# Placing the high and low part of each hidden chunk side by side in one buffer

**Trace summary.** The page is one execution under the profiler, slowest core; times in us unless marked ns, Lnnn a source line. Parts: engine busy times, 40 slices in busy tenths (PEclk is TensorE's granted clock), DMA queues, the critical chain, the costliest instruction groups (busy, mean ns, idle before and its releaser), DMA issues.

```text
span 3864.6 us, 73434 instructions
## 1 busy us (share of the span) xinstructions
PE 3543.4 (92%) x27694; PEld 3385.4 (88%) x27694; DVE 2634.8 (68%) x4333; ACT 1678.4 (43%) x2936; POOL 174.1 (5%) x240
## 2 busy tenths in 40 slices
PE   0799999992789999999999999999988999999998
PEld 0798888892689999999999999889855999999998
DVE  7886433589977878787887878652247576677554
ACT  0542111541254545444454545552226465555443
POOL 0000000002600000000000000000000000000000
PEclk8899999996899999999999999999989999999999
DMA  9887773550378677777778686632210445555554
GB/s 411 332 327 258 286 275 139 175 175 33 130 262 303 243 295 254 292 262 285 270 266 295 253 312 248 234 120 98 103 60 1 153 171 190 194 195 192 166 181 147
DMA packets 130105, 829.57 MB, mean 215 GB/s; under 512 B 12832, under 2 KB 29344, under 8 KB 38816
## 3 DMA queue, kind: packets, MB, share of 16 engines
q1 hardware_dynamic: 88416, 619.20, 44.6%
q0 software_dynamic: 24768, 189.80, 13.1%
q10 hardware_dynamic: 16640, 16.78, 1.3%
HBM read 806.86 MB, written 18.87 MB: 214 GB/s over the span
## 4 chain that ended last, share of the span: by engine, by line
PE 78%; issue 7%; DVE 7%; DMA 5%; ACT 1%; DVEq 0%; SPq 0%; POOL 0%; ACTq 0%; POOLq 0%
PE ps L962 21%; PE ps L963 21%; PE ps L964 21%; PE ps L937 6%; DMA arena<-in_ada 2%; DMA ring<-in_peer_down 2%; PE ps L1024 1%; PE ps L1026 1%; PE ps L1027 1%; DMA ada<-in_ada 1%; DVE arena L1655 1%; PE ps L995 1%; DVE arena L1656 1%; PE ps L1283 1%; DVE ring_low L1432 0%
## 5 line engine op out<-in xcount | busy, mean ns | idle before, releaser
L526 ACT ACTIVATE w_parts<-ring 128x512 fp32r<-128x512 f32 x1352 | 836.0, 631 | 1010.9 <-PE ps L964 744.3
L964 PE MATMUL ps<-x_high,ring_low 128*128 128x256 f32 (+1 forms) x4448 | 1253.5, 282 | 0.0
L1432 DVE TENSOR_TENSOR ring_low<-ring,w_parts 128x512 fp32r<-128x512 f32 x1352 | 875.6, 688 | 447.7 <-ACT w_parts L526 430.5
L962 PE MATMUL ps<-x_high,w_parts 128*128 128x256 f32 (+1 forms) x3040 | 866.4, 285 | 96.4 <-DVE ring_low L1432 78.8
L963 PE MATMUL ps<-x_low,w_parts 128*128 128x256 f32 (+1 forms) x3040 | 863.7, 284 | 0.0
L964 PEld LDWEIGHTS ps<-x_high,ring_low 128*128 128x128 f32 x4448 | 839.7, 189 | 7.8
L962 PEld LDWEIGHTS ps<-x_high,w_parts 128*128 128x128 f32 x3040 | 574.9, 189 | 107.0 <-DVE ring_low L1432 80.2
L963 PEld LDWEIGHTS ps<-x_low,w_parts 128*128 128x128 f32 x3040 | 574.8, 189 | 8.2
L962 PE MATMUL ps<-at_high,w_parts 128*128 128x256 f32 x2048 | 567.9, 277 | 0.0
L964 PE MATMUL ps<-at_high,ring_low 128*128 128x256 f32 x2048 | 565.4, 276 | 0.0
L963 PE MATMUL ps<-at_low,w_parts 128*128 128x256 f32 x2048 | 565.4, 276 | 0.0
(11 more groups left out here) (222 smaller groups left out, 5295.4 us busy)
## 6 DMA issues: line engine op xcount, KB each, us to landing
ada<-in_ada POOLq DMA_DIRECT2D x160, 1024.0 KB, 7.2
ring<-in_peer_down SPq DMA_DIRECT2D x128, 1024.0 KB, 5.1
ring<-in_peer_up SPq DMA_DIRECT2D x128, 1024.0 KB, 5.4
ring<-in_w_in SPq DMA_DIRECT2D x102, 1024.0 KB, 6.2
ring<-in_w_up SPq DMA_DIRECT2D x88, 1024.0 KB, 4.8
ring<-in_w_down SPq DMA_DIRECT2D x64, 704.0 KB, 4.1
arena<-in_ada SPq DMA_DIRECT2D x32, 1024.0 KB, 19.6
ring<-in_w_out SPq DMA_DIRECT2D x16, 1024.0 KB, 4.9
```

The costliest lines, as they stand in the source:

```text
L526: return nc.scalar.activation(*a, **k)
L962: mm(to, w_high, high(k), start=(k == 0), stop=False)
L964: ins = mm(to, w_low, high(k), start=False, stop=(k == k_all - 1))
L1432: vv.tensor_tensor(ring_low[:, slot, cols], ring[:, slot, cols], parts[:, m, 0:w].bitcast(F32), ALU.subtract).then_inc(lo_ready, 1)
```

**Old kernel.**

| what | value |
|---|---|
| measured time, median of 3 | 3873.75 us (3872.88 to 3873.92) |
| the profiled execution, time | 3866.33 us |
| its span | 3864.6 us |
| mean granted TensorE clock | 0.966 |
| PE busy | 3543.4 us, 92% of the span, 27694 matmuls |
| VectorE busy | 2634.8 us, 68% |
| ScalarE busy | 1678.4 us, 43% |
| chain that ended last | PE 78%, issue 7%, VectorE 7%, DMA 5% |

**Task.**

```python
def _conv_ffn(h, w_up, conv_w, conv_b, w_down):
    g, u = jnp.split(h @ w_up, 2, axis=-1)       # D_FF = 5632
    T = g.shape[1]
    pad = CONV_W // 2                            # CONV_W = 3
    gp = jnp.pad(g, ((0, 0), (pad, pad), (0, 0)))
    g = sum(gp[:, j:j + T] * conv_w[j] for j in range(CONV_W)) + conv_b
    return (jax.nn.silu(g) * u) @ w_down
```

**Modification.** One buffer holds, for each of the 44 chunks, the high part and right behind it the low part. It lies where the high parts began and takes 88 KB; the weight pieces move from KB 76 to KB 120 of the area. The weight pieces are used by the up and the down stage. No instruction is added, dropped or reordered.

```diff
-        HH, HL = split_room("hidden_high", 32, FF, T), split_room("hidden_low", 92 + 2 * APART, FF, T)
-        WF = split_room("w_parts_ff", 76 + APART, DEEP, PB * P)
+        hidden_both = split_room("hidden", 32, FF, 2, T)
+        HH, HL = hidden_both[:, :, 0, :], hidden_both[:, :, 1, :]
+        WF = split_room("w_parts_ff", 120 + APART, DEEP, PB * P)
```

**Predicted.** TensorE was taken to bound both feed-forward stages. A down-stage saving of 12.7 to 14.4 us, with half or nothing also possible and 25 us lost in the up stage as the risk, led to 3862 us, range 3857 to 3877.

**After the run.** The kernel needs nearly the same time, 0.35% less.

The kernel now takes 3858.22 us (median of six, 3855.45 to 3867.88); the kernel before, run beside it, 3873.32 us. The ratio is 0.9965, 95% interval 0.9952 to 0.9978: faster by 0.35%, which is 13.6 us, and the interval leaves 5 us either way (the two medians lie 15.1 us apart). The stage itself is read from the traces, more closely than that.

What follows compares the result with a forecast made beforehand.

Steps and rivals of the forecast that it cites:

- its sum: Down stage: 2112 matmuls save 6.0 to 6.8 ns each at the up stage's pace, 12.7 to 14.4 us.
- What bounds the stage: Both feed-forward stages: TensorE busy for all of each window; addresses it reads, not waits or clock, make the down stage slow.
- That split: Down stage: half of the 12.7 to 14.4 us saving possible if only the distance or only the offset counts.
- the pace of the down stage: Down stage: one matmul each 119.0 to 119.8 ns, against 113.0 ns in the up stage.
- The way to the other side: Up stage: moved weight pieces bring slow pace, 4224 matmuls cost 25 us more, down gains 13; about 3886 us; slower: 0.12.

**Why the prediction was right, and where its terms were off.**

The forecast was 3862 us in a range of 3857 to 3877; measured were 3858.22 us, near the low end, as the saving was larger than its sum had it.

**What bounds the stage: right.** The forecast took TensorE as the bound in both feed-forward stages and the addresses that it reads as the cause of a slow down stage, by excluding waits and the clock. TensorE is busy for all of every window there before and after, at a granted clock of 1.00, and no instruction changed. In the down stage of the kernel before a matmul started every 120.9 ns, in the up stage, with the same shape, every 113.3; after, the down stage has the up stage's pace. The tail, from the down stage's first matmul to the end of the span, took 274.8 us before and 258.8 us after.

**The main cause: the low parts lay 128 bytes off a multiple of 256 bytes,** counted from the start of the area, while the high parts lay on one. With the low parts alone moved by 896 bytes, to a whole KB from the high parts, and everything else as before, the kernel took 3858.46 us against 3872.22, ratio 0.9964 (0.9950 to 0.9978), and the tail was 258.8 us: the whole effect of the change, whose ratio is 0.9965. With 256 bytes in place of 128 the tail was 258.8 us as well. With 128 bytes put between high and low parts that lie 4 KB apart, by which the low parts are off in one group of four chunks and the high parts in the next, the tail was 270.2 us and no gain of the whole kernel was left (3870.11 us against 3873.04, ratio 0.9994, 0.9984 to 1.0003). The offset slows more than the product that reads the low parts: before, the two that read only high parts lasted 283 ns and that one 287, after, all three 276.

**What the change is named for does nothing.** The forecast named the offset and the distance together and left open which counts, with half the gain for either alone. That split was wrong: the offset is worth all, the distance nothing, and the point of 3862 us, which lies above the 3859 to 3861 us that the full saving gives, came out high. With high and low in two separate buffers one behind the other, the kernel took 3859.44 us, ratio 0.9961 (0.9947 to 0.9975), like the interleaved one. Moving the pieces by 44 KB is free as well: the up stage has 708 matmuls in 80 us before and after.

**The sum: the step that was mis-sized is the pace of the down stage.** It was put at 119.0 to 119.8 ns, by dividing 20 us by the 168 or 167 matmuls that the window lists, and the saving at 6.0 to 6.8 ns a matmul, 12.7 to 14.4 us. The tail says 16.0 us, 7.6 ns a matmul. The count in a window is not of starts alone: it takes in the matmuls that are under way at the window's start, two of them here, which is over 1% of 168 and little of 708. Windows of 100 us of the kernel before, up and down stage (the number behind the first x is the count of matmuls), have less of that:

```profile
3400.00:3500.00 100.00, 100.00 (x885) 100.00 (x884) 70.01 (x130) 56.70 (x96) 0.00 (x0) 1.00 0.57 195
...
3700.00:3800.00 100.00, 100.00 (x829) 100.00 (x828) 52.19 (x83) 46.45 (x77) 0.00 (x0) 1.00 0.54 180
```

The down stage of the changed kernel:

```profile
3700.00:3800.00 100.00, 100.00 (x885) 100.00 (x884) 54.20 (x86) 49.70 (x83) 0.00 (x0) 1.00 0.58 191
```

Less two each, that is 113.3 and 120.9 ns before and 113.3 ns after. The measured 13.6 us of the whole kernel (5 us either way by its interval) holds both sums, so that the forecast time came out in its range does not check this term; the tail does.

**The way to the other side: not taken, but real.** The forecast feared that the moved weight pieces would slow the 4224 matmuls of the up stage, 25 us in all. They moved by 44 KB, a multiple of 256 bytes, and nothing came of it. In a layout in which they had moved by 128 bytes more than such a multiple, and the low parts lay 128 bytes off too, the up stage fell from 708 to 682 matmuls in 80 us and the kernel took 3885.91 us, ratio 1.0033 (1.0021 to 1.0046); with the pieces 128 bytes further the up stage was back at 708. An estimate adds up: 4224 matmuls at 117.6 instead of 113.3 ns are 18 us, less the 5.7 us by which the tail was shorter than before (269.1 us), 12 to 13 us against 13.7 measured between the medians. The danger was in the remainder, not in the distance.

**What fell, and what stays open.** That only the difference between the high and the low part counts is refuted: with both 128 bytes off, the down stage stayed slow in all three profiled executions (tails of 269.8 to 270.6 us). Nor is a moving operand 128 bytes off always slow: the output projection reads its chunks at the same 128-byte offset at 113.4 ns a matmul, by the starts in its timeline without the few steps over 130 ns. Giving the down stage that projection's offsets of chunks and pieces, by the remainder to 512 bytes, left it slow in the one trace of that layout (a tail of 269.8 us). With both off, ten times fell into two groups, near 3857 and near 3868 us; every profiled one was of the upper group, so whether the pace itself switches between executions, or the time is lost ahead of the down stage, isn't known. Which relation among the moving chunk, the piece and the ring slot makes the matmuls slow isn't settled.

**What to carry to other kernels.**

When two stages issue the same matmul without waits at the same clock and one has the slower pace, look at the addresses of what TensorE reads: here 128 bytes were worth 7.6 ns on each of 2112 matmuls, and moving one buffer by 896 bytes gave what a new layout gave. In this kernel the pace was fast in every layout tried with the chunks at a multiple of 256 bytes and the pieces 64 bytes past one; copying the offsets of the output projection, a fast stage with its chunks 128 bytes off, didn't help. So start from such multiples, and check the pace of every stage that reads a moved buffer. Take a pace from long windows or from first start to end, since short windows count what straddles their edge.

**What the runs showed of the hardware that was not expected.**

- A matmul of 128x128 by 256 fp32r columns had four paces at a granted clock of 1.00, by layout alone: 113.3 ns (before, up stage; 885 less two in 100 us), near 117.6 (pieces moved by 128 bytes, up stage; 682 less two in 80 us), near 118.8 (high and low 128 bytes off; 170 or 171 less two in 20 us), 120.9 (low parts alone 128 bytes off; 829 less two in 100 us). One buffer at a bad offset slows also the products that don't read it (283 ns against 276 for those with the high parts alone). The Trainium skill, "TensorE: Matmul & The Clock Gate", section "Back-to-back issue gap", gives the columns over 2.4 GHz plus 2.5 ns as the gap of an isolated matmul, by which 109.2 ns is an estimate for 256 columns; the fastest pace here, in a stream with a weight load for each matmul, is 4 ns above it.
- The slow pace is not made by more work of the other engines or the transfers: VectorE and ScalarE were less busy in the slow down stage (10.73 and 8.95 us of 20) than in the up stage (56.70 and 45.35 us of 80), at the same DMA share of 0.55.
- What happens inside TensorE's reads, no trace here shows. The Trainium skill, "SBUF — State Buffer", section "A bandwidth-pool intuition that's wrong (but worth ruling out)", states that TensorE has a second, independent read port for weight loads and that contention in SBUF is structural rather than a shared bandwidth. That the up stage went from 708 to 682 matmuls in 80 us by 128 bytes of the pieces' address, with its moving operand in place, suggests that the two reads are not independent in these layouts; it doesn't say where they meet.
- Executions of one layout fell into two groups some 10 us apart (3856.84 to 3858.33 and 3867.18 to 3873.53 us with both parts 128 bytes off); the cause is open.
